# A hybrid decoder layer on eight cores: feed-forward pieces spread differently over the mixing stages

### Which function is being tuned?

```python
x = x + 0.5 * _swiglu(_rms_norm(x, ffn1_norm), ffn1_w1, ffn1_w3, ffn1_w2)   # D_FF = 2816
proj = _rms_norm(x, mix_norm) @ w_in        # q,k,v of 8 heads | q,f,i,g of 4 recurrent heads
A = dilated attention on 8 heads (QK-norm, partial rotary), three patterns
R = _hgrn2(...)                             # state 128x128, chunks of 64, head norm, SiLU gate
x = x + concat(A, R) @ w_out
x = x + 0.5 * _swiglu(_rms_norm(x, ffn2_norm), ffn2_w1, ffn2_w3, ffn2_w2)
```

### What does the change do?

Three entries of one table. In the q, k, v stage each of nine steps takes two pieces and not three, in each of four rounds. The input and gate projection takes none and not one per tile. Each step of the recurrence takes six and not five. The diff, and the places that read the table:

```diff
-FILL = {"qk": 3, "att": 1, "ig": 1, "hg": 5, "gap": 4}
+FILL = {"qk": 2, "att": 1, "ig": 0, "hg": 6, "gap": 4}
```

### What does the profiler show before the change?

One profiled execution on the slowest core, in us unless ns is written; L12 is line 12 of the kernel. 1 busy time (PEld: TensorE's weight loads), 2 busy tenths in 40 slices (PEclk: granted clock), 3 DMA queues, 4 the chain that ended last, 5 costly groups with the idle time before them and its releaser, 6 DMA issues.

```text
span 3292.4 us, 46740 instructions; the slowest of 8 cores (3257.6 to 3292.4 us)
## 1 busy us (share of the span) xinstructions
PE 2818.0 (86%) x15832; PEld 1340.3 (41%) x15832; DVE 1367.1 (42%) x2561; ACT 869.9 (26%) x1682; POOL 390.2 (12%) x553
## 2 busy tenths in 40 slices
PE   3998899898989889886569789998898846999999
PEld 1443344444545444443234445454344422344444
DVE  2332332454444433677334344454256743332331
ACT  2111311342333232223323323333222221112110
POOL 1000000213021110012112121121101110000000
PEclk9998999999999999997789899999999968999999
DMA  7677424545455562244878773645513446225313
GB/s 168 138 188 184 139 71 155 171 131 161 140 144 153 143 145 87 82 114 80 233 220 210 166 209 103 191 129 146 152 65 86 132 111 218 77 77 182 112 65 125
DMA packets 222793, 461.01 MB, mean 140 GB/s; under 512 B 68640, under 2 KB 93216, under 8 KB 221920
## 3 DMA queue, kind: packets, MB, share of 16 engines
q1 hardware_dynamic: 190240, 404.55, 39.3%
q0 software_dynamic: 32320, 53.48, 11.0%
HBM read 411.55 MB, written 99.88 MB: 155 GB/s over the span
## 4 chain that ended last, share of the span: by engine, by line
PE 64%; DMA 20%; DVE 7%; issue 4%; ACT 2%; POOL 2%; SPq 1%; DVEq 0%; POOLq 0%; ACTq 0%
PE ps L579 17%; PE ps L572 16%; PE ps L589 14%; PE ps L615 5%; PE ps L680 3%; DMA xt<-xs 3%; DMA vsc<-stage 3%; DMA rden<-stage 2%; DMA w2s<-w2b 2%; DVE stage L1078 2%; PE ps L658 1%; DMA w13s<-w13b 1%; DMA xt<-x 1%; PE ps L692 1%; PE ps L639 1%
## 5 line engine op out<-in xcount | busy, mean ns | idle before, releaser
L589 PE MATMUL ps<-w2s,gT 128*128 128x512 bf16 x2112 | 504.4, 388 | 88.0 <-DMA w2s<-w2b 62.8
L572 PE MATMUL ps<-hT,w13s 128*128 128x512 bf16 x2112 | 514.8, 388 | 61.1 <-DMA w13s<-w13b 25.9
L579 PE MATMUL ps<-hT,w13s 128*128 128x512 bf16 x2112 | 506.7, 383 | 6.0 <-DVE stage L931 3.5
L928 DVE SCALAR_TENSOR_TENSOR tu<-ft,ps 128x512 f32<-128x512 f32 x352 | 241.6, 686 | 589.0 <-PE ps L579 582.8
L791 ACT ACTIVATE ft<-ps 128x512 f32<-128x512 f32 x352 | 210.1, 597 | 922.9 <-PE ps L572 922.9
L589 PEld LDWEIGHTS ps<-w2s,gT 128*128 128x128 bf16 x2112 | 200.2, 99 | 341.1 <-issue 134.6
L572 PEld LDWEIGHTS ps<-hT,w13s 128*128 128x128 bf16 x2112 | 203.3, 99 | 310.3 <-issue 91.2
L579 PEld LDWEIGHTS ps<-hT,w13s 128*128 128x128 bf16 x2112 | 196.0, 98 | 272.8 <-issue 74.8
L993 DVE TENSOR_TENSOR stage<-stage,cb_sb 128x512 bf16<-128x512 bf16 (+1 forms) x304 | 137.5, 458 | 207.6 <-ACT stage L848 199.4
L615 PE MATMUL ps<-stage,hTm 128*128 128x384 bf16 x1024 | 184.3, 334 | 35.4 <-DVE stage L1001 15.8
L848 ACT ACTIVATE stage<-ps 128x512 bf16<-128x512 f32 (+1 forms) x304 | 163.4, 590 | 168.6 <-PE ps L639 168.4
(11 more groups left out here) (106 smaller groups left out, 2763.3 us busy)
## 6 DMA issues: line engine op xcount, KB each, us to landing
w13s<-w13b SPq DMA_DIRECT2D x220, 512.0 KB, 3.8
w2s<-w2b SPq DMA_DIRECT2D x100, 512.0 KB, 7.1
xt<-xs SPq DMA_DIRECT2D x64, 512.0 KB, 5.2
w13s<-w POOLq DMA_DIRECT2D x44, 512.0 KB, 7.7
w13b<-w13s SPq DMA_DIRECT2D x44, 512.0 KB, 6.8
xt<-x SPq DMA_DIRECT2D x32, 512.0 KB, 5.8
xr<-x SPq DMA_DIRECT2D x64, 256.0 KB, 4.1
xs<-xr SPq DMA_DIRECT2D x64, 256.0 KB, 2.9
```

The lines of the kernel that those rows point to most:

```text
L572: ins = e.matmul(C.ps[:, bank, :], lhsT=C.w13[n % R13][:, 0, kc, :], rhs=C.hT[th][:, kc, :], start=(kc == 0), stop=(kc == 7))
L579: ins = e.matmul(C.ps[:, bank, :], lhsT=C.w13[n % R13][:, 1, kc, :], rhs=C.hT[th][:, kc, :], start=(kc == 0), stop=(kc == 7))
L589: ins = e.matmul(C.ps[:, bank, :], lhsT=C.gT[t // 4][:, c, (t % 4) * 128:(t % 4 + 1) * 128], rhs=C.w2s[m % R2][:, c % 4, :], start=(c == 0 ...
L928: e.scalar_tensor_tensor(out=C.tu[:, :], in0=C.ft[u % 2][:, :], scalar=1.0, in1=C.ps[:, bank, :], op0=ALU.add, op1=ALU.mult).then_inc(C.se ...
```

### How long did it take before?

| what | value |
|---|---|
| measured time | 3307.66 us median of 3 (3298.25 to 3637.94) |
| profiled execution | 3293.91 us, its span 3292.4 us on core 2 |
| spans of the eight cores | 3257.6 to 3292.4 us |
| granted TensorE clock | mean 0.946 on core 2 (0.946 to 0.951 over the cores) |
| busy: TensorE (PE) / VectorE (DVE) / ScalarE (ACT) / GpSimd (POOL) | 86% / 42% / 26% / 12% |
| chain that ended last | PE 64%, DMA 20%, DVE 7% |
| window 1225 to 1250 us (input and gate projection) | PE 25.00 us busy of 25 |
| window 1325 to 1350 us (recurrence, w1 and w3 pieces) | PE 20.51, DVE 20.41 us of 25 |
| window 625 to 650 us (first q, k, v stage) | PE 18.21 us of 25 |
| window 2600 to 2800 us (end of the second recurrence, and on) | PE 118.73 us of 200, clock 0.79 |

### Faster or slower?

New time over old: 1.0094, so slower.

The changed kernel takes 3328.94 us (median of 7 runs, 3318.74 at best) against 3307.66 us (median of 7, 3283.19 at best). The ratio is 1.0094 with a 95% interval of 1.0054 to 1.0135: about 0.9% slower. Some executions of either kernel had one die (four of the eight cores) at a lower clock; they stand in the medians of 7 and are left out of every ratio here.

The account below looks back on a forecast made before the run. TensorE was taken to set the pace while it has feed-forward pieces to run between the steps. Gains of 96 us for two sequences less 43 us of costs left 53 us: 3255 us, range 3210 to 3300.

Parts of the forecast that it names:

- the pieces run out before, and the last five blocks are bare: Recurrence before: 217 of 272 pieces spent early, 55 last eleven blocks; the last five blocks and the closing step run bare.
- the 11.2 us of the forecast: Recurrence before: a bare block takes 11.2 us, waiting on its own VectorE chain; the block's own TensorE work is 5.6.
- a bare block that is filled wins 5.7 us, 28 us per sequence: Recurrence: about 5.7 us of TensorE wasted per bare block; five bare blocks filled gain 28 us per sequence.
- 15 us in all for blocks with w1 and w3 pieces: Recurrence: a 15 us deduction for such blocks, in which VectorE is nearly as busy as TensorE.
- the prediction's sum: Whole kernel: 96 us gained for two sequences, less 43 us of costs, leaves 53 us.
- twelve pieces disappear in the closing stretch, 20 us per sequence: Closing idle stretch of the recurrence: some twelve pieces fit into TensorE's idle time, gaining 20 us per sequence.
- the q, k steps of the second mixing would be hurt by a w3 piece ahead of their vector work: Second mixing's q, k steps: a w3 piece's VectorE work falls ahead of their chain; part of a 20 us deduction.
- the 8 us we put down for its norms: First round of q, k, v: an 8 us deduction where the norms already hold it up.
- The way named for a slower kernel: q, k, v steps latency bound at 1.5 us or more in 64 steps, six-piece blocks stalling 3 us on VectorE: 3320 us.

Follow-up runs that it names:

- the fastest variant: Changed kernel, one of two pieces ahead of the state chain moved behind it, one more piece in the gap ahead of the first recurrence: 3263.88 us, one execution.
- the slowest arrangement: Changed kernel with one of the two pieces ahead of the state chain moved behind it, here its first recurrence: ratio 1.0121 to the kernel before.

### Why was the prediction wrong?

Forecast was 3255 us, with 3210 to 3300 as the range; it came to 3328.94 us, 0.9% slower and not 1.6% faster.

**The cause.** In the recurrence, added feed-forward pieces lengthened the blocks by their whole TensorE time, because they were put where the engines' fixed orders turn them into waits. A w3 piece brings two VectorE instructions. Where they stand in VectorE's order ahead of the state chain (the eight updates of the recurrent state) or of the keys, VectorE waits for the piece's matmuls first, and TensorE later waits for VectorE. From the first to the sixteenth block the first recurrence took 28 more w1 and w3 pieces at 1.73 us, eight more w2 matmuls (1.73 in all) and four norms at 0.45: 52.0 us of TensorE work. It grew by 53.8 us, from 232.7 to 286.5. The second took 56.7 us more work and grew by 64.6, from 230.3 to 294.9. Nothing was absorbed. What shows that the placement did it: with the same six pieces per block, one of them moved behind the state chain, and a w1 piece first in each block, the same stretch took 252.7 us, and the whole kernel 3263.88 us in the one execution that can be compared, inside the forecast range. With a w3 piece first it took 327.1 us. Where the place was good, blocks of w1 and w3 pieces took 16.8 us; in the changed kernel 19.9 or 21.5.

**Right: the pieces run out before, and the last five blocks are bare.** Three of them per recurrence can be timed from opening to opening: 10.9 to 12.3 us, for about 6 us of own TensorE work, in 45 of 48 cases over the eight cores. The other three took 14.1 to 16.7 us; the longest, on the core that the prediction read, waited 6.38 us for a load of weights, which the 11.2 us of the forecast left out. The bare blocks are gone afterwards.

**Wrong: a bare block that is filled wins 5.7 us, 28 us per sequence, against 15 us in all for blocks with w1 and w3 pieces.** This is the step that failed. The 15 us were a guess from how busy VectorE was beside TensorE. Measured, a block with five pieces of w1 and w3 took 16.8 to 19.8 us (median 17.6) for 14.6 of TensorE work, and one with six mostly 19.7 to 21.9 (median 19.9) for 16.3. One with five, in the kernel before (core 2), waits for the keys (their transposition is L713) in the same way:

```profile
1335.20 1.90 PE L692 MATMUL ps<-hTm,stage 128*128 128x512 bf16 x8
...
1349.84 0.38 PE L713 MATMUL ps<-cb_sb,stage 128*128 128x128 bf16 x4 [2.52 <-DVE stage L1047]
...
1352.44 1.90 PE L692 MATMUL ps<-hTm,stage 128*128 128x512 bf16 x8
```

The idle time was not filled but handed on: on core 5 TensorE stood idle for 36.4 us of the first to sixteenth block before and for 37.5 us after, then in bare blocks and now in about ten blocks, formerly six, with w1 and w3 pieces. Taking only the 16 pieces out of the gate stage, a test of this sum, won 24 to 26 us there and cost 15 in the blocks (232.7 to 247.8); the kernel became 0.4% faster and not the 1.0 to 1.1% that the prediction's sum gives. With the sixth piece taken away again and the rest of the change kept, the kernel took 3308.64 us, equal to before within its interval (ratio 1.0013, against 1.0094 with it). So the sixth piece makes most of the loss, and the gain of the gate stage's part went when the q, k, v stage gave its 36 pieces as well.

**The same step seen from the engines.** The prediction compared VectorE's busy share with TensorE's. The share was not the limit: the fastest variant had VectorE busy for 79 us in 100, the changed kernel for 67, the slowest for 54. Cutting the vector work of the pieces to 8 columns brought the blocks only from 20 to 18 us, with 16.3 us of TensorE work in them, so the amount of vector work is about half of the excess; the other place and order of the pieces, with all their vector work, took out nearly all of it.

**Wrong: twelve pieces disappear in the closing stretch, 20 us per sequence.** From the sixteenth block's opening to the output projection, where two of the bare blocks lie as well, 23 pieces (36 us of work) lengthened the first stretch by 32 us (36.0 to 68.1) and 20 pieces (32 us) the second by 31 (36.1 to 67.2), so 4 us and less than 1 us were won. The trace shows two reasons, neither isolated by a run: pieces stand in TensorE's order ahead of the last block's transposition, which the output projection waits for, and pieces wait for weights, 5.50 and 4.66 us in two of the gaps, while the DMA engines are busy all of the time.

**Missed: 16.8 us in the output projection between the two mixings.** The stream now ends right there, so that its last act, the fetch of the next feed-forward's first weights, runs beside the residual tiles; those took 24.1 us to land, and TensorE stood for 24.5 us. No run isolates this, but one bears on it: with one piece more ahead of the first recurrence and one moved behind the state chain, the fetches went out some 20 us earlier against the projection. It took 135.1 us, as before, and TensorE instead waited 22.5 us ahead of it for its input rows (14.2 us in the kernel before, 3.43 in the changed one). The long wait moved with the fetches. The Trainium skill, "Trainium Kernel Development and Optimization", section "Key Constraints", says that transfers issued by SyncE, ScalarE and GpSimd share the same 16 DMA engines and interleave. The trace agrees: the weights go out from GpSimd's queue and the tiles from SyncE's, at a DMA share of 1.04.

**Right in kind: the q, k steps of the second mixing would be hurt by a w3 piece ahead of their vector work.** Priced were 20 us. The stages saved 71.8 us in the first mixing and 40.0 in the second, 32 less. One more piece ahead of the second mixing, which swaps the places of w1 and w3 pieces, gave 21.4 of it back (584.0 to 562.6 us), and the kernel came to a ratio of 1.0038 and not 1.0094. The first mixing lost none of the 8 us put down for its norms: it saved 12 us more than the 59.5 us of TensorE work that left it.

**The other side.** The way named for a slower kernel, latency-bound q, k steps together with blocks that stall by 3 us, at 3320 us, is near to what happened. The blocks' half of it carried the result. It should have been given more weight: the idle 4.5 us of TensorE in 25 in the window of blocks with w1 and w3 pieces stood in the profile before.

### What carries over to other kernels?

Filler closes a gap only if it stands between the moment the other engine starts and the moment TensorE needs its result; a piece whose own vector work stands ahead of that start moves the whole chain. Look at what a piece asks of the other engines in their own order, since a w3 piece that brings two vector instructions behaves unlike the w1 piece with the same matmuls, and an odd or even count decides which of them stands where. And before moving filler into a stage, read a block of that stage which already has filler of the same kind: if TensorE is idle there all the same, more of that kind is not absorbed until its place is changed.

### What did the runs show of the hardware that was not expected?

With one of six pieces moved behind the state chain, one piece of eight matmuls more, ahead of the input and gate projection, moved a stage of 15 blocks from 327.1 to 252.7 us with no other edit: it made the w1 piece and not the w3 piece the first of each block. The engines keep to their program order, so a two-instruction step of VectorE (1.4 us, and 3.20 us of waiting for its matmuls in the slowest arrangement) can hold ScalarE's cast, the tanh behind the cast, VectorE again and then TensorE. On TensorE's side, the Trainium skill, "TensorE: Matmul & The Clock Gate", section "Step-by-step: what each phase is for", says that matmuls themselves stay in program order and only weight loads are pulled ahead. The trace agrees: the transposition L713 waited 2.53 us for the keys, and the w1 piece behind it, which waited for nothing of its own when its turn came, did not pass it.

A lower clock came with the idle time. In the slowest arrangement, where TensorE waited about 2.5 us twice in a block, the granted clock was 0.85 over 100 us, and pieces of eight matmuls that take 1.89 us at clock 1.00 took 3.59 right behind such waits, the lower of the two levels, 1.2 and not 2.4 GHz. In the fastest one the granted clock was 1.00. The number of matmuls in the stage is the same, so the price can be read: of the 74 us between the two, TensorE's busy time makes 32 (270.8 against 238.5, medians of the eight cores) and its idle time 40 (54.8 against 14.4).
